# Gate and up of the last feed-forward pass as pairs of seven block products, and the S5 store moved behind the head loads

## The edit

In the last pass, from part 2 on, the two hidden tiles of a part are computed together, gate first and then up. The weight block of the pair (two tiles by two halves of the contraction) and the activations (two halves of the contraction by two column halves of 288) form 2 x 2 blocks, which are multiplied in seven block products in place of eight, with sums of blocks as operands. The sums of the activations are made once, in four slots of the parts before (`half_dve`, `half_hi`, `half_lo`). The sums of the weights are made by VectorE for each pair (`weight_sums`). High parts come from ScalarE, block by block of 512 columns; the low parts of blocks 4 and 6 come from VectorE, the others from GpSimd. Partial products are copied out of PSUM by ScalarE and added by VectorE. The down stage of a part comes one part later than its gate and up. Apart from that, the store of the S5 input (all but its first 128 rows) is issued behind the first loads of the S5 stage in place of before them.

```diff
--- before.py
+++ after.py
+        W_FIRST, HALVES = 2, 16
...
+                for i in range(2):
+                    XS.append(("pair", w, w_mat[:, :, (2 * p + i) * P:(2 * p + i + 1) * P]))
+                for j in range(7):
+                    unit_no[(w, j)] = len(UNITS)
+                    UNITS.append(dict(w=w, j=j, size=1, raw=len(XS) - 2))
...
+                if no == 3:
+                    for step in (("pair", 0), ("pair", 1), ("pair", 2), ("down", 0), ("pair", 3), ("wino", W_FIRST)):
+                        yield (step[0], layer, half, step[1])
+                    for p in range(W_FIRST, PARTS):
+                        yield "wdown", layer, half, p - 1
+                        yield ("wino", layer, half, p + 1) if p + 1 < PARTS else ("wdown", layer, half, p)
+                    continue
...
+        for w in range(0, NW, 2):
+            sg, su = WG[w]["slot"], WG[w + 1]["slot"]
+            ahead = WG[w - 1]["slot"] + 1 if w else sg - 1
+            SLOTS[ahead]["xs"].append(w)
+            SLOTS[ahead]["xu"] += [unit_no[(w, j)] for j in range(4)]
+            SLOTS[sg]["xu"] += [unit_no[(w, 4)], unit_no[(w, 5)], unit_no[(w, 6)], unit_no[(w + 1, 0)]]
+            for j in range(1, 7):
+                w_at[(w, j)] = unit_no[(w + 1, j)]
+            part = WG[w]["p"] - 1
+            w_at[(w + 1, 1)], w_at[(w + 1, 3)] = unit_no[("down", part, 0)], unit_no[("down", part, 1)]
+            SLOTS[WG[w - 1]["slot"] if w else sg - 2]["xl"] += [WG[w]["raw"] + i for i in range(4)]
+            SLOTS[sg]["xl"] += [UNITS[unit_no[("down", part, i)]]["raw"] for i in range(2)]
+        SLOTS[WG[NW - 1]["slot"] + 1]["xu"] += [unit_no[("down", PARTS - 1, i)] for i in range(2)]
+        SLOTS[WG[NW - 1]["slot"]]["xl"] += [UNITS[unit_no[("down", PARTS - 1, i)]]["raw"] for i in range(2)]
...
+        def low_on_dve(u):
+            return UNITS[u]["w"] is not None and UNITS[u]["j"] in (4, 6)
+        def weight_sums(dve, w, which):
+            R = WG[w]["raw"]
+            a11, a12, a21, a22 = raw_slab(R)[:, 0:512], raw_slab(R)[:, 512:D], raw_slab(R + 1)[:, 0:512], raw_slab(R + 1)[:, 512:D]
+            s1, s2 = ws[:, 0, :], ws[:, 1, :]
+            if 1 in which:
+                raw_in(dve, R)
+                raw_in(dve, R + 1)
+                if w:
+                    low_made(dve, unit_no[(w - 1, 4)])
+                else:
+                    dve.wait_ge(sem("x_lo"), HALVES)
+                    dve.wait_ge(sem("yo_mm"), 8)
+                dve.tensor_tensor(s1, a21, a22, ALU.add).then_inc(sem("s_d"), 1)
+                dve.wait_ge(sem("s_d"), 4 + 4 * w + 1)
+                dve.tensor_tensor(s2, s1, a11, ALU.subtract).then_inc(sem("s_d"), 1)
+                dve.wait_ge(sem("s_d"), 4 + 4 * w + 2)
+                dve.tensor_tensor(a21, a11, a21, ALU.subtract).then_inc(sem("s_d"), 1)
+            if 4 in which:
+                if w:
+                    low_made(dve, unit_no[(w - 1, 6)])
+                dve.wait_ge(sem("s_d"), 4 + 4 * w + 3)
+                dve.tensor_tensor(ws4[:], a12, s2, ALU.subtract).then_inc(sem("s_d"), 1)
+        def half_dve(dve, k):
+            def row(v, f):
+                return v[:, f * 576:(f + 1) * 576].bitcast(F32)
+            if k:
+                dve.wait_ge(sem("x_lo"), 4 * k)
+            r0, r1 = trow[:, 0, :], trow[:, 1, :]
+            free(dve.tensor_tensor(r0, row(hB, k), row(lB, k), ALU.add))
+            own(dve, dve.tensor_tensor(r1, row(hB, k + 4), row(lB, k + 4), ALU.add))
+            own(dve, dve.tensor_tensor(tsum[:, 0, :], r0[:, W_N:576], r0[:, 0:W_N], ALU.subtract))
+            free(dve.tensor_tensor(r0[:, W_N:576], r1[:, W_N:576], r0[:, W_N:576], ALU.subtract))
+            own(dve, dve.tensor_tensor(tsum[:, 1, :], r1[:, W_N:576], tsum[:, 0, :], ALU.subtract))
+            dve.tensor_tensor(tsum[:, 2, :], r1[:, 0:W_N], tsum[:, 1, :], ALU.subtract).then_inc(sem("s_d"), 1)
+        def half_hi(act, k):
+            act.wait_ge(sem("s_d"), k + 1)
+            for i in range(4):
+                act.activation(half_sum(i, k, 0), half_src(i), ACT.Copy).then_inc(sem("x_hi"), 1)
+        def half_lo(pool, k):
+            for i in range(4):
+                pool.wait_ge(sem("x_hi"), 4 * k + i + 1)
+                pool.tensor_tensor(half_sum(i, k, 1), half_src(i), half_sum(i, k, 0).bitcast(F32), ALU.subtract).then_inc(sem("x_lo"), 1)
+        ROLE = "XZXYXYX"
+        def moving(j, k):
+            if j in (2, 3, 4, 5):
+                i = {4: 0, 2: 1, 3: 2, 5: 3}[j]
+                return half_sum(i, k, 0), half_sum(i, k, 1)
+            o = (k + (4 if j else 0)) * 576 + (W_N if j == 6 else 0)
+            return hB[:, o:o + W_N], lB[:, o:o + W_N]
+        def wino_pe(pe, w):
+            for j in range(7):
+                at = UNITS[unit_no[(w, j)]]["pos"] % 8
+                low_made(pe, unit_no[(w, j)])
+                if j in (0, 1, 3):
+                    bank_free(pe, WG[w]["earlier"][ROLE[j]])
+                else:
+                    pe.wait_ge(sem("x_cp"), 4 * w + {2: 1, 4: 2, 5: 3, 6: 4}[j])
+                out = ps[:, WG[w]["banks"][ROLE[j]], 0:W_N]
+                for k in range(4):
+                    o = 512 * (at % 2) + k * P
+                    wh, wl = whi[:, at // 2, o:o + P], wlo[:, at // 2, o:o + P]
+                    bh, bl = moving(j, k)
+                    pe.matmul(out, wh, bh, start=j in (0, 1, 3) and k == 0, stop=False, skip_group_check=True)
+                    pe.matmul(out, wh, bl, start=False, stop=False, skip_group_check=True)
+                    mm = pe.matmul(out, wl, bh, start=False, stop=k == 3, skip_group_check=True)
+                mm.then_inc(sem("w_pr"), 1)
+        def wino_act(act, w):
+            g = WG[w]
+            bank = {r: ps[:, b, 0:W_N] for r, b in g["banks"].items()}
+            silu = w // 2 * 4
+            for j in range(7):
+                if j in (0, 2, 3, 4):
+                    c = {0: 0, 2: 1, 3: 2, 4: 3}[j]
+                    if w and c < 2:
+                        act.wait_ge(sem("c_v"), cv_no[(w - 1, "ZY"[c])])
+                    elif w:
+                        act.wait_ge(sem("c_v"), cv_no[(w - 1, "S")])
+                    else:
+                        act.wait_ge(sem("yo_mm"), 8)
+                    act.wait_ge(sem("w_pr"), 7 * w + j + 1)
+                    act.activation(wk[:, c, :], bank[ROLE[j]], ACT.Copy).then_inc(sem("x_cp"), 1)
+                if not g["up"]:
+                    if j == 2:
+                        act.wait_ge(sem("c_v"), cv_no[(w, "Z")])
+                        act.activation(ab4[:, 0, :], ab4[:, 0, :], ACT.Silu).then_inc(sem("use_a"), 1)
+                    elif j == 5:
+                        act.wait_ge(sem("c_v"), cv_no[(w, "S")])
+                        act.activation(ab4[:, 3, :], ab4[:, 3, :], ACT.Silu).then_inc(sem("use_a"), 1)
+                    elif j == 6:
+                        act.wait_ge(sem("w_pr"), 7 * w + 7)
+                        if w:
+                            act.wait_ge(sem("c_v"), cv_no[(w - 1, "X")])
+                        else:
+                            for b in range(2):
+                                act.wait_ge(sem(f"y_out{b}"), 16 * 2)
+                        act.activation(ab4[:, 1, :], bank["X"], ACT.Silu).then_inc(sem("use_a"), 1)
+                        act.wait_ge(sem("c_v"), cv_no[(w, "Y")])
+                        act.activation(ab4[:, 2, :], ab4[:, 2, :], ACT.Silu).then_inc(sem("use_a"), 1)
+                if (w, j) in w_at:
+                    unit_hi(act, w_at[(w, j)])
+        def wino_dve(dve, w):
+            g, n = WG[w], w // 2
+            bank = {r: ps[:, b, 0:W_N] for r, b in g["banks"].items()}
+            kept = fb4 if g["up"] else ab4
+            def finish(b, first=None):
+                dve.wait_ge(sem("use_a"), USES["a"] + 4 * n + {0: 1, 3: 2, 1: 3, 2: 4}[b])
+                f = fb4[:, b, :]
+                if first is None:
+                    own(dve, dve.tensor_tensor(f, f, ab4[:, b, :], ALU.mult))
+                else:
+                    dve.tensor_tensor(f, first, ab4[:, b, :], ALU.mult).then_inc(sem("c_v"), 1)
+                    dve.wait_ge(sem("c_v"), cv_no[(w, "X")])
+                dve.tensor_copy(hid_block(w, b)[0], f).then_inc(sem("hid_hi"), 1)
+            if not g["up"]:
+                if w:
+                    dve.wait_ge(sem("c_v"), cv_no[(w - 1, "X")])
+                else:
+                    for b in range(2):
+                        dve.wait_ge(sem(f"y_out{b}"), 16 * 2)
+            elif n:
+                dve.wait_ge(sem("hid_lo"), len(ups) + 4 * n)
+            else:
+                dve.wait_ge(sem("hid_lo"), len(ups))
+            dve.wait_ge(sem("w_pr"), 7 * w + 2)
+            dve.wait_ge(sem("x_cp"), 4 * w + 1)
+            dve.tensor_tensor(kept[:, 0, :], bank["Z"], wk[:, 0, :], ALU.add).then_inc(sem("c_v"), 1)
+            if g["up"]:
+                dve.wait_ge(sem("c_v"), cv_no[(w, "Z")])
```

(143 more changed lines are left out.)

86 lines of the change are left out of this document (79 added, 7 removed).

## The program it belongs to

```python
def swiglu(h, w_gate, w_up, w_down):
    return (jax.nn.silu(h @ w_gate) * (h @ w_up)) @ w_down
...
        xp = xp + swiglu(rmsnorm(xp, norm_ffn[layer]), ffn_w_gate[layer], ffn_w_up[layer], ffn_w_down[layer])
        xs = xs + swiglu(rmsnorm(xs, norm_ffn[layer]), ffn_w_gate[layer], ffn_w_up[layer], ffn_w_down[layer])
```

## Baseline

| | |
|---|---|
| median of 3 runs | 2515.78 us (2513.57 to 2516.25) |
| profiled execution | 2516.34 us, span 2514.6 us |
| mean granted TensorE clock | 0.986 |
| TensorE matmuls (PE) | busy 2433.1 us, 97%, 16058 instructions |
| TensorE weight loads (PEld) | busy 2214.2 us, 88% |
| VectorE (DVE) | busy 1152.6 us, 46% |
| ScalarE (ACT) | busy 861.1 us, 34% |
| GpSimd (POOL) | busy 1223.4 us, 49% |
| chain that ended last | TensorE 88%, VectorE 5%, GpSimd 2%, DMA 1% |

### Profiler output for the unedited kernel

The page is one execution under the profiler, slowest core; times in us unless marked ns, Lnnn a source line. Parts: engine busy times, 40 slices in busy tenths (PEclk is TensorE's granted clock), DMA queues, the critical chain, the costliest instruction groups (busy, mean ns, idle before and its releaser), DMA issues.

```text
span 2514.6 us, 39538 instructions
## 1 busy us (share of the span) xinstructions
PE 2433.1 (97%) x16058; PEld 2214.2 (88%) x16058; DVE 1152.6 (46%) x1990; ACT 861.1 (34%) x1234; POOL 1223.4 (49%) x766
## 2 busy tenths in 40 slices
PE   7999988899999999999999999899999999999998
PEld 6999967688789788999999888788888979999998
DVE  6799568756521522534444316443543142223223
ACT  5323345654532423122222434132234243121213
POOL 5455432433365646434444658344445565444544
PEclk9999989899999999999999999999999999999999
DMA  6228776353254543454444333555553223322222
GB/s 174 95 72 320 258 194 140 89 155 109 70 166 157 184 150 93 137 147 130 126 143 118 93 92 92 158 154 162 154 157 85 78 75 118 92 77 85 78 83 72
DMA packets 413923, 322.46 MB, mean 128 GB/s; under 512 B 86752, under 2 KB 370336, under 8 KB 412592
## 3 DMA queue, kind: packets, MB, share of 16 engines
q1 hardware_dynamic: 406656, 292.07, 40.1%
q0 software_dynamic: 5936, 26.69, 2.7%
q10 hardware_dynamic: 1152, 1.18, 0.1%
HBM read 258.78 MB, written 61.10 MB: 127 GB/s over the span
## 4 chain that ended last, share of the span: by engine, by line
PE 88%; DVE 5%; POOL 2%; issue 2%; ACT 2%; DMA 1%; SPq 0%; POOLq 0%; DVEq 0%; ACTq 0%
PE ps L259 27%; PE ps L261 26%; PE ps L260 26%; DVE sa L715 1%; PE ps L757 1%; PE ps L773 1%; PE ps L1641 1%; PE ps L1635 1%; PE ps L1616 1%; PE ps L744 1%; PE ps L747 1%; DMA bt<-dBT 1%; POOL wlo L253 1%; PE ps L1520 1%; DVE fbuf L345 1%
## 5 line engine op out<-in xcount | busy, mean ns | idle before, releaser
L253 POOL TENSOR_TENSOR wlo<-raw,whi 128x1024 fp32r<-128x1024 f32 x332 | 806.3, 2433 | 762.8 <-ACT whi L249 761.3
L259 PE MATMUL ps<-hB,whi 128*128 128x320 f32 (+1 forms) x1792 | 535.0, 299 | 3.9 <-POOL lB L1807 3.2
L260 PE MATMUL ps<-lB,whi 128*128 128x320 f32 (+1 forms) x1792 | 531.8, 297 | 0.0
L261 PE MATMUL ps<-hB,wlo 128*128 128x320 f32 (+1 forms) x1792 | 531.7, 297 | 0.0
L249 ACT ACTIVATE whi<-raw 128x1024 fp32r<-128x1024 f32 x332 | 346.8, 1053 | 515.6 <-PE ps L261 392.1
L1306 DVE TENSOR_TENSOR fb<-ps,ab 128x512 f32<-128x512 f32 (+2 forms) x156 | 83.6, 536 | 866.7 <-PE ps L261 792.6
L259 PE MATMUL ps<-hA,whi 128*128 128x512 f32 x896 | 357.8, 399 | 2.6 <-POOL lA L1272 0.9
L260 PE MATMUL ps<-lA,whi 128*128 128x512 f32 x896 | 350.9, 392 | 0.0
L261 PE MATMUL ps<-hA,wlo 128*128 128x512 f32 x896 | 350.6, 391 | 0.0
L259 PE MATMUL ps<-rh,whi 128*128 128x320 f32 (+2 forms) x1032 | 343.0, 332 | 7.6 <-DVE xA L1317 4.4
L259 PEld LDWEIGHTS ps<-hB,whi 128*128 128x128 f32 x1792 | 341.5, 191 | 6.8 <-POOL lB L1807 3.7
(11 more groups left out here) (315 smaller groups left out, 3502.3 us busy)
## 6 DMA issues: line engine op xcount, KB each, us to landing
raw<-in_ffn_w_gate SPq DMA_DIRECT2D x88, 512.0 KB, 3.9
raw<-in_ffn_w_up SPq DMA_DIRECT2D x88, 512.0 KB, 3.9
raw<-in_ffn_w_down SPq DMA_DIRECT2D x88, 512.0 KB, 3.3
raw<-in_ssm_w_glu SPq DMA_DIRECT2D x32, 512.0 KB, 4.0
raw<-in_ab_w_in SPq DMA_DIRECT2D x20, 512.0 KB, 4.4
raw<-in_ab_w_out SPq DMA_DIRECT2D x16, 512.0 KB, 3.8
bt<-dBT SPq DMA_DIRECT2D x16, 512.0 KB, 3.9
tm<-dT SPq DMA_DIRECT2D x16, 512.0 KB, 4.2
```

The costliest lines, as they stand in the source:

```text
L253: pool.tensor_tensor(wlo[:, slot(t), :], raw[:, t % 2, :], whi[:, slot(t), :].bitcast(F32), ALU.subtract).then_inc(sem("w_lo"), 1)
L259: pe.matmul(out, wh, rh, start=first, stop=False)
L260: pe.matmul(out, wh, rl, start=False, stop=False)
L261: return pe.matmul(out, wl, rh, start=False, stop=last)
```

## Timing with the edit

Run time went up by 1.6%.

The changed kernel takes 2557.19 us (median of 4 runs, 2555.27 to 2559.21); the kernel before took 2514.68 us in runs beside it. The ratio is 1.0165, with a 95% interval of 1.0148 to 1.0182: 42.5 us slower. The profiled execution has a span of 2553.1 us.

A forecast was written before the change was run, and what follows sets the result against it. TensorE was taken as the limit in the last feed-forward pass, busy 40.00 of 40 us. The terms -28.7 + 16 + 3 - 6 = -15.7 us gave 2500 us, range 2484 to 2512.

The forecast's parts named there:

- the price of a weight sum: Start of eight down stages: a 512-column VectorE operation takes 0.70 us, so four weight sums take 2.8 us.
- the stall: Start of eight down stages: TensorE waits 2 us for a PSUM bank, eight times, 16 us in all.
- the clock behind a wait: Matmuls after a TensorE wait: the prediction had no term for a lower clock there.
- the sums of the activations: Sums of the hidden halves, in four slots busy with the other half's output: 3 us lost.
- The saving: Nine paired stages, gate and up: 84 matmuls each instead of 96, 216 fewer at 132.9 ns, 28.7 us saved.
- Inside the block products: Copies and low parts have at least one product (1.6 us) of lead; nothing counted.
- The S5 store: First loads of the S5 stage: with the large store behind them, 6 us back over both halves.
- The way named for a slower kernel: Each of 18 block-product stages waits some 2.5 us more, adding 45 us: about 2545 us; chance of slower 0.08.

## Looking back

### Why the prediction was wrong

The main cause: four weight sums of VectorE stood in front of the evictions of the down stage, and TensorE stood still for some 6 us in each of eight down stages and ran 2.6 us longer in each at the lower clock behind it. With the same sums put between the evictions the kernel took 2495.4 us in place of 2557.2, 62 us less, though no work was taken from any engine. Three terms of the forecast failed: the price of a weight sum, which made the stall 2 us; the clock behind a wait, which was put at nothing without a reason; and the sums of the activations, 3 us where 8 were lost.

- **The saving was right.** A part (gate, up and down of two hidden tiles) was forecast to lose 24 of 288 matmuls at 132.9 ns, 3.2 us; the forecast's 84 in place of 96 is for gate and for up each, and its 216 over nine parts is right. Once nothing held TensorE up, with the sums spread and GpSimd kept out of the end of the up block, a part took 35.3 us against 38.4 us before: 3.1 us in each of nine parts, 28 us of the 28.7 forecast. The matmuls themselves cost what they did before.

- **The place of the stall was right, its size was wrong.** The forecast had VectorE ending the up block in 0.9 us and making four sums in 2.8 us, for a stall of 2 us. In the trace the end of the up block took 3.0 us beyond the last up matmul and the sums 5.2 us, and TensorE stood still for 0.57 and 5.18 us and some shorter gaps, about 6 us (a part lost 9.0 us, 2.6 of them to the clock). The step that failed is the price of a 512-column VectorE operation, 0.70 us. It was read from operations with one operand in PSUM, and the new ones have both in SBUF while GpSimd works on SBUF too. They lasted 0.7 to 1.8 us, and sums of 288 columns 2.12 us that take 0.46 us alone. A held-up operation of 512 columns ended 0.55 us behind the end of GpSimd's each time, one of 288 columns 0.32 us. With GpSimd's low parts cut to 8 columns the same operations took 0.46 and mostly 0.7 us, and the wait fell to 2.9 us, near the forecast. The Trainium skill has a rule for this in "SBUF — State Buffer", section "SBUF: two separate sides": VectorE, when it has two SBUF inputs, and a GpSimd operation that reads SBUF take turns at a shared pair of ports, one whole instruction at a time. The trace agrees: an operation with one operand in PSUM was not held up (0.46 us for 288 columns, inside a GpSimd operation).

- **The clock was left out.** The forecast priced a wait by its length alone. Behind a 5 us wait the 256-column matmuls came 0.21 us apart in place of 0.12, the level of 1.2 GHz in place of 2.4, for some 28 matmuls. With 30 matmuls, whose result nobody reads, put into each of eight waits the kernel took 2538.0 us, 19.2 us less, at a granted clock of 1.00. The Trainium skill, "TensorE: Matmul & The Clock Gate", section "What's actually happening", has these two levels, with the lower one following idleness; the trace agrees (0.213 us for 256 columns is 1.2 columns per ns).

- **Sum over the eight parts that were timed** (of nine): 352.2 us in the changed kernel against 8 x 35.3 = 282.4 us unhindered, 69.8 us lost where 16 were forecast.

- **Inside the block products** nothing was counted, and that was right: no wait of the changed kernel lies between products. VectorE's low parts of two of seven blocks made no difference to the changed kernel: with all of them on GpSimd it took 2557.8 us. (With the sums spread and GpSimd out of the end of up they gave 3.3 us, 2485.7 against 2489.0.)

- **The sums of the activations** were put at 3 us and cost 8. The 480 matmuls of the last pass ahead of the paired stages took 63.5 us before and 71.5 us in the changed kernel. All of it lies in one place: a wait of 4.8 us for a weight slab, and a lower clock behind it (0.79 over the 16 us around it). In the fastest kernel, with the weight sums spread and GpSimd out of the end of up, they took 73.2 us. Two other orders of the activation sums only moved the wait (2486.8 and 2487.2 us).

- **The S5 store**, moved alone, gave 12.3 us in place of 6. The wait went, as forecast (6.8 us to 1.2), and the clock behind it was left out again: 32 small matmuls fell from 2.19 to 1.22 us and seven of 512 columns from 0.43 to 0.23 us each, 2.4 us. The forecast had also read only the load of the second half: at that of the first, TensorE had waited 3.1 us, and with the clock behind that wait 4.7 us went there.

- **The way named for a slower kernel** came near in time (2545 us) but not in cause: it had a wait in each of the 18 block-product stages, for copies, sums or low parts, and the waits stood in the eight down stages behind them.

Together, from the two profiled executions (2514.6 and 2553.1 us): -13.0 us up to the start of the last pass, where the store acts; +8.0 ahead of the paired stages; +45.0 in the eight parts timed, which is -24.8 for the matmuls and +69.8 for stalls and clock; and -1.5 behind them, with the ninth part's saving. That is 38.5 us. The medians differ by 42.5 us; the other 4 us are differences between executions of one kernel.

### What to carry to other kernels

Before an engine that works in order gets new operations, look at what stands behind them in its queue: the same four sums cost 62 us ahead of the evictions that give PSUM banks back and far less between them (36.5 us a part in place of 44.3). Price an operation from a row with the same kinds of operands and the same neighbours at work; a VectorE operation on two SBUF operands beside a busy GpSimd can last several times its own time. And price a wait of TensorE with the matmuls at half the clock that can come behind it: here 2.4 to 2.6 us more behind waits of 5 and 6.8 us.

### What the runs showed of the hardware that was not expected

- A VectorE sum of 288 columns lasted 2.12 us beside a GpSimd operation and 0.46 us without; the one with a PSUM operand took 0.46 us beside it. A held-up sum ended a fixed time behind GpSimd's operation, 0.32 us for 288 columns and 0.55 us for 512. The long duration shows as busy time, so the busy share of VectorE (53%) contains waiting.
- GpSimd's low part of 512 columns took about 1.3 us in some places of the changed kernel, and 1.71 to 1.76 us in those where a VectorE sum had just waited for the end of the GpSimd operation before it.
- TensorE's clock was at its lower level behind waits of 3.1, 5 and 6.8 us, behind waits of 2.9 us in some parts and not in others (granted clock 0.92 and 1.00, 40.9 and 38.3 us a part, in one run), and not behind the 1.3 us that were left when the rest of the wait was filled. Which waits in between lower it was not settled.
